# Decoder kernel on eight cores: a page's keys as one bank of 512 columns, the raw scores as one product of their own

## The chip, the cores and the metric

The kernel runs on the 8 cores of one Trainium2 chip, all with the same program and no exchange between them. The metric is device time in microseconds (us) of the slowest core; several runs are given by their median. The engines of a core are PE (matmul), ACT (scalar), DVE (vector), POOL and SP. Here POOL and SP mostly issue DMA transfers.

## The reference, cut to what matters

Two decoder layers run for a shared prompt of 256 tokens and for one sample token per core. A layer projects, runs four head groups (a state-space scan, an mLSTM, latent attention C, cross-attention D into a memory), gates them and projects back. The change touches the sample token's latent attention over 16 pages of 128 cached tokens:

```python
k_nope = rms_norm(jnp.einsum('bkr,rhd->bkhd', all_lat, lp['w_uk']), lp['kn_nope_g'])
s = (jnp.einsum('bqhd,bkhd->bhqk', qn, k_nope) + jnp.einsum('bqhr,bkr->bhqk', qr, k_rope)) * scale
p = jax.nn.softmax(s, axis=-1)
ctx = jnp.einsum('bhqk,bkc->bqhc', p, lat)
```

A cached token's latent has 256 numbers and each of the 4 heads takes 128 key numbers from it. Of the keys the kernel needs only the sum of squares per token and head (for the norm). The raw score is the latent times the "absorbed query", 4 vectors of 256 numbers, one for a head.

## The kernel before, in words

Each engine has one instruction stream per layer, in an order written out by hand; semaphores tie the streams together. For a layer, PE does the projections of all tokens, the prompt's attention and recurrences, and then the page stage: L1364 runs `page_keys(l, j)` for j = 0 to 15, with other small products put behind certain pages. After the stage come the output tiles (L1406 in layer 0, L1422 in layer 1), which are mixed with the small steps that end the sample's attention: `max_by_row`, `max_spread`, `context`, `by_feature`, `up_values`.

`page_keys` (L784) makes a page's keys in two halves of two heads. A half is two accumulating products, 260 columns wide for half 0 (4 of them are the absorbed query) and 256 wide for half 1, each half in its own bank of PSUM. With `KEY_SETS = 2` pages 0, 2, 4 ... share banks 0 and 1, pages 1, 3, 5 ... banks 2 and 3, so PE can't start page j before ACT has squared page j-2. In fp32 each product is two PE instructions, so a page is 8.

ACT's `square` (L1521) copies the 4 raw-score columns to `raws` and squares both halves into `sqd[j % 2]`. For page j it first waits for `key_sum` of page j-2 on DVE (L1932), which sums the squares per head. ACT's loop at L1842 also carries, in order: `decay` behind pages 0 and 1 (it waits for the sample's states from DMA), `rotary_rows` and `mem_exp` behind page 3, `prompt_squares` behind pages 4 and 5 (each waits for DVE's `gate_prompt`, L2013), `mem_probs_out` (L1567) behind page 6, `mem_context_rows` behind page 9, `ml_root` behind pages 11 to 14. DVE's loop at L2618 carries `update` behind pages 1 and 2, `gated` behind 3, `gate_prompt` behind 4 and 5, `mix_ml` ahead of pages 12 to 15, `mem_gated` behind 12.

On PE, `broadcast_rows` (L845) stands behind pages 0, 1 and 2; `rotary_turned` and `mem_probs_turned` behind 5; `mem_context` (L833), which waits for `mem_probs_out`, behind page 8; sums of a norm (L732) behind 9; `ml_sums` (L1360) behind 10 to 13; `mem_context_turned` behind 11. POOL's queue issues the gathers of the page latents, each held back by `k_mm`, the count of finished pages, and then the output weights.

After the pages ACT takes the root of the sums (`k_rs`), DVE's `softmax_max` (L1966) multiplies `raws` by it, adds the rotary scores out of bank 7 and takes a maximum.

Of the kernel before, what the change touches and what calls it, by code (L numbers as in the profile page):

```python
# [22 lines left out]
P = 128  # L23
# [11 lines left out]
HEADS = 4  # L35
# [93 lines left out]
(PRE, PRE_T, ROT, MEM_S, NQ, ROT_T, PX_T, PX_Y, PX_YT, MX_T, MX_B, CX, DEN, CR, UV, UV_T) = range(1, 17)  # L129
ROT_ROW, PX_EXP, PX_TC, PX_ROW = range(1, 5)  # L130
PRE_IN, PRE_ROW, PRE_OUT, PX_MAX, PX_INV, UV_ROW = range(1, 7)
# [11 lines left out]
KEY_SETS = 2  # L143
# [11 lines left out]
def build(nc, d):  # L155

    ctx = ExitStack()
    with ctx:
# [22 lines left out]
        wk = sb("wk", [P, 4, 260])  # L181
# [14 lines left out]
        vz = sb("padded_vectors", [P, 17, 32])  # L196
# [36 lines left out]
        ctx_z = vz[:, 9:17, :].rearrange("p (c h) n -> p c h n", c=2)  # L233
        ident = cst[:, K_ID:K_ID + P]
# [111 lines left out]
        sample_mm, sample_act, sample_dve = sig("sample_mm_steps", 16), sig("sample_act_steps", 4), sig("sample_dve_steps", 6)  # L346
# [16 lines left out]
        k_mm, k_sq, k_red = sig("key_mm", 2 * PAGES), sig("key_squares", 2 * PAGES), sig("key_sums", PAGES)  # L363
# [26 lines left out]
        def _(sp):  # L390
# [35 lines left out]
            for l in range(DEPTH):  # L426
# [9 lines left out]
                sp.dma_start(wk[:, :, 4:260], small[:, 0:1024].rearrange("p (a n) -> p a n", a=4)).then_inc(wsm_in.sem, 16)  # L436
# [80 lines left out]
        def _(pool):  # L517
# [53 lines left out]
            for l in range(DEPTH):  # L571
# [34 lines left out]
                for j in range(PAGES // 2, PAGES):  # L606
                    if 8 < j < 12:
                        pool.wait_ge(*fin_mm(l, j - 8))
                    if j >= 12:
                        pool.wait_ge(*k_mm(l, j - 11))  # L610
                    gather(latT[:, j, :], "latT", lat_rows[:, l, j:j + 1], latT_in[j // 4])
                pool.wait_ge(*fin_saved(l, 48))
                for j in range(PAGES):
                    pool.wait_ge(*k_mm(l, 2 * min(j + 2, PAGES)))
                    gather(latN[:, j, :], "lat", lat_rows[:, l, j:j + 1], latN_in)
# [8 lines left out]
        def _(pe):  # L624
# [261 lines left out]
            for l in range(DEPTH):  # L886
# [100 lines left out]
                def product(k):  # L987
# [9 lines left out]
                    for h in range(0 if k == 5 else 2):  # L997
                        if k < 5:
                            parts = [(uq[k - 3][:, h, i, 0:P], pt[:, CQ + i, :]) for i in range(Q_TILES)]
                        else:  # L1000
                            parts = [(wk[:, 2 * i + k - 6, 4 + h * P:4 + (h + 1) * P], pt[:, CKV + i, :]) for i in range(2)]
# [362 lines left out]
                for j in range(PAGES):  # L1364
# [13 lines left out]
                    if j == PX_YT_AT:  # L1378
                        mem_context_turned(l)

# [52 lines left out]
                if l == LAST:  # L1433
                    pe.wait_ge(*k_sq(l, 2 * PAGES - 2))
# [22 lines left out]
                pe.wait_ge(*k_sq(l, 2 * PAGES - 2))  # L1457
# [8 lines left out]
                pe.wait_ge(*k_sq(l, 2 * PAGES))  # L1466
# [16 lines left out]
        def _(act):  # L1483
# [128 lines left out]
            for l in range(DEPTH):  # L1612
# [229 lines left out]
                for j in range(PAGES):  # L1842
                    for half in range(2):
                        square(l, j, half)
# [37 lines left out]
        def _(dve):  # L1882
# [49 lines left out]
            def key_sum(l, j):  # L1932

                dve.wait_ge(*k_sq(l, 2 * j + 2))
# [31 lines left out]
            def softmax_max(l):  # L1966

                dve.wait_ge(*k_rs(l, 1))
                tt(prob[:, :, :], raws[:, :, :], ssq[:, :, :], ALU.mult)
                dve.drain()  # L1970
                dve.wait_ge(*sample_mm(l, ROT_T))
                for j in range(2):
                    to = prob[:, :, :].rearrange("p (s g j) h -> p j s g h", s=2, g=4)[:, j]
                    turned = ps[:, 7, j * P:(j + 1) * P].rearrange("p (g n) -> p g n", g=4)[:, :, 0:2 * HEADS]
                    tt(to, turned.rearrange("p g (s h) -> p s g h", s=2), to, ALU.add)
# [31 lines left out]

            def mem_gated(l, z):

                dve.wait_ge(*sample_mm(l, PX_YT))  # L2010
                tt(z, ps[:, 7, 384:512:32].rearrange("p (h b) -> p h b", b=NB), z, ALU.mult)
# [66 lines left out]
            for l in range(DEPTH):  # L2078
# [247 lines left out]
                def pre_outputs():  # L2326

                    dve.wait_ge(*sample_mm(l, PRE_T))
                    copy(wk[:, 0::2, 0:HEADS], ps[:, 6, 0:256].rearrange("p (c n) -> p c n", c=2)[:, :, 0:P:32]
# [288 lines left out]
                for j in range(PAGES):  # L2618
# [7 lines left out]
                    if j == PX_YT_AT + 1:  # L2626
                        mem_gated(l, zs[:, 12:16, zc])
# [280 lines left out]
```

## Time and profile before

| what | us |
|---|---|
| median of 3 runs | 624.31 (624.04 to 625.53) |
| the profiled execution | 620.9 |
| span of its slowest core, core 5 | 619.0 |
| spans of the other cores | 599.6 to 617.6 |

The profiled execution's own time is 1.9 us more than its longest span and 3.4 us under the median of the timed runs. A row of the chain of waits is one piece: start, length, engine and line. A row of the timeline is start, length, engine, line, operation, tiles, shapes, count, and in brackets the idle time ahead of it with what ended it. The last matmul of a row has its drain in the length, so start to start is read where rows follow each other.

### The profile page before, as it was taken

The page shows a single profiled execution, that of the slowest core. Times are in us where ns is not written, and L with a number is a line of the kernel's source. Part 1 is how long each engine was busy: PE and PEld are TensorE (multiplying, and loading weights), DVE is VectorE, ACT ScalarE, POOL GpSimd, SP SyncE. Part 2 cuts the span into 40 slices and gives each one's busy share as a digit, 9 for nine tenths or more (in the row PEclk, how much of TensorE's full clock was granted, in tenths as well). Part 3 has the DMA queues.
Part 4 walks back from the last instruction along what each step waited for, and adds up shares of the span by engine and source line. Part 5 has one row for each costly group of instructions (what it writes and reads, how often), then busy time and mean ns, then how long its engine had stood idle before and what let it go on. Part 6 is the DMA issues. An engine that isn't in the chain of part 4 may idle for free.

```text
span 619.0 us, 7850 instructions; the slowest of 8 cores (599.6 to 619.0 us)
## 1 busy us (share of the span) xinstructions
PE 573.8 (93%) x2977; PEld 434.6 (70%) x2977; DVE 243.0 (39%) x709; ACT 179.2 (29%) x411; POOL 140.8 (23%) x197
## 2 busy tenths in 40 slices
PE   4899999999999999998997999999989898987996
PEld 3688878667877686876785788887764446665842
DVE  3322476011126645467532121223663345234431
ACT  2011623022218432284620000022530452044521
POOL 1011111001302023145321111111400434254340
PEclk9899999999999999999999799999999999699899
DMA  8666694454224037373221545773995947594263
GB/s 177 212 178 192 170 311 127 156 210 138 92 69 124 2 100 195 112 211 79 77 77 30 175 139 166 277 223 120 251 311 186 312 160 260 151 340 149 78 196 135
DMA packets 31400, 103.22 MB, mean 167 GB/s; under 512 B 5582, under 2 KB 8446, under 8 KB 28802
## 3 DMA queue, kind: packets, MB, share of 16 engines
q0 software_dynamic: 19728, 71.32, 37.9%
q1 hardware_dynamic: 11058, 30.34, 15.7%
q10 hardware_dynamic: 576, 1.05, 0.5%
q8 instruction: 24, 0.39, 0.3%
q14 instruction: 14, 0.11, 0.1%
HBM read 97.57 MB, written 5.12 MB: 166 GB/s over the span
## 4 chain that ended last, share of the span: by engine, by line
PE 76%; DMA 12%; DVE 5%; ACT 2%; issue 2%; SPq 1%; DVEq 1%; ACTq 0%
PE ps L696 27%; PE ps L1406 9%; PE ps L793 5%; DMA ring<-in_weights 5%; PE ps L965 4%; PE ps L941 3%; DMA lat<-in_weights 3%; PE ps L655 2%; PE ps L1003 2%; PE ps L732 2%; DMA states<-in_mlC 2%; PE ps L1422 2%; PE ps L724 2%; DMA cst<-in_cst 1%; DMA xT<-in_xT 1%
## 5 line engine op out<-in xcount | busy, mean ns | idle before, releaser
L696 PE MATMUL ps<-uT,ring 128*128 128x257 f32 x832 | 188.3, 382 | 2.0 <-ACT pt L1636 1.1
L696 PEld LDWEIGHTS ps<-uT,ring 128*128 128x128 f32 x832 | 155.6, 190 | 29.2 <-issue 6.0
L522 POOL DMA_DIRECT2D ring<-in_weights x105 | 57.0, 545 | 395.4 <-PE ps L696 215.5
L793 PE MATMUL ps<-wk,lat 128*128 128x260 f32 (+1 forms) x256 | 62.6, 393 | 7.1 <-ACT QR L1529 5.5
L1406 PE MATMUL ps<-pt,ring 128*128 128x257 f32 x256 | 60.2, 394 | 5.6 <-DMA ring<-in_weights 5.2
L793 PEld LDWEIGHTS ps<-wk,lat 128*128 128x128 f32 x256 | 48.5, 195 | 18.6 <-ACT QR L1529 7.1
L1406 PEld LDWEIGHTS ps<-pt,ring 128*128 128x128 f32 x256 | 49.7, 197 | 14.6 <-DMA ring<-in_weights 5.6
L1488 ACT ACTIVATE scr<-ps,cst 128x514 f32<-128x514 f32 (+5 forms) x16 | 11.7, 734 | 110.0 <-PE ps L704 64.1
L577 POOL DMA_INDIRECT lat<-in_lat,lat_rows x32 | 31.1, 973 | 40.6 <-PE ps L793 30.4
L577 POOL DMA_INDIRECT lat<-in_latT,lat_rows x32 | 32.4, 1014 | 16.9 <-issue 7.9
L1622 ACT ACTIVATE pt<-ps 128x257 f32<-128x257 f32 x18 | 6.9, 384 | 89.3 <-PE ps L696 89.3
L2126 DVE SCALAR_TENSOR_TENSOR xc<-pt,par,xc 128x255 f32<-128x255 f32 (+2 forms) x72 | 28.9, 480 | 0.4
L2104 DVE COPY pt<-ps 128x257 f32<-128x257 f32 x15 | 6.4, 425 | 57.3 <-PE ps L696 57.3
L941 PE MATMUL ps<-lat 128*128 128x256 f32 x128 | 28.3, 381 | 0.0
L965 PE MATMUL ps<-lat 128*128 128x512 f32 x64 | 27.9, 593 | 0.5 <-DMA lat<-in_weights 0.5
L941 PEld LDWEIGHTS ps<-lat 128*128 128x128 f32 x128 | 24.1, 190 | 4.3 <-issue 1.1
L724 PE MATMUL ps<-xc,ring 128*128 128x257 f32 x64 | 18.9, 452 | 8.3 <-DVE xc L2053 7.4
L655 PE MATMUL ps<-ring,u_own 128*33 128x256 f32 x144 | 21.7, 439 | 2.0 <-ACT own_by_token L1632 1.0
L724 PEld LDWEIGHTS ps<-xc,ring 128*128 128x128 f32 x64 | 14.3, 231 | 12.4 <-DMA ring<-in_weights 9.1
L965 PEld LDWEIGHTS ps<-lat 128*128 128x128 f32 x64 | 12.1, 190 | 15.3 <-issue 14.8
L2118 DVE COPY pt<-ps 128x257 f32<-128x257 f32 x12 | 5.1, 426 | 35.9 <-PE ps L696 35.9
L2679 DVE TENSOR_TENSOR xT<-ps,xT 128x257 f32<-128x257 f32 x8 | 3.4, 426 | 38.6 <-PE ps L1406 38.6
(493 smaller groups left out, 751.3 us busy)
## 6 DMA issues: line engine op xcount, KB each, us to landing
ring<-in_weights POOLq DMA_DIRECT2D x104, 512.0 KB
lat<-in_weights SPq DMA_DIRECT2D x8, 1024.0 KB, 8.2
pt<-in_weights POOLq DMA_DIRECT2D x6, 1024.0 KB, 12.3
lat<-in_weights SPq DMA_DIRECT2D x4, 576.0 KB, 4.4
lat<-in_memT SPq DMA_DIRECT2D x2, 1024.0 KB, 8.8
wsm<-in_wsm SPq DMA_DIRECT2D x2, 1024.0 KB, 12.5
states<-gatescr SPq DMA_DIRECT2D x2, 1024.0 KB, 6.9
pt<-gatescr SPq DMA_DIRECT2D x4, 512.0 KB, 5.4
```

The source lines that it names most:

```text
L522: pool.dma_start(ring[:, at % 2, a * 1024:a * 1024 + wide], weights[:, a * 1024:a * 1024 + wide]).then_inc(slot_in[at % 2][a].sem, 16)
L577: pool.indirect_dma_start(out=to, out_offset=None, in_=d[table], in_offset=bass.IndirectOffsetOnAxis(ap=rows_, axis=0)).then_inc(done.sem, 16)
L655: last = mm(ps[g * GROUP:g * GROUP + OWN_N, FILL_BANK, 0:OWN_W], uo[:, at, :], w[:, k, g, :], start=at == 0, stop=at == KT - 1)
L696: last = mm(ps[:, bank, 0:T], w[:, k, :], u3[:, k, :], start=k == 0, stop=k == KT - 1)
L724: last = mm(ps[:, 2 + a, 0:T], w[:, a, k, :], xg[:, k, :], start=k == 0, stop=k == KT - 1)
L732: last = mm(ps[:, bank + i, 0:width], ones[0:n, :], t, start=j == 0, stop=j == len(group) - 1)
L793: last = mm(ps[:, 2 * (j % KEY_SETS) + half, 0:260 - first], latT[:, j, c * P:(c + 1) * P], wk[:, 2 * c + half, first:260], start=c == 0, ...
L941: last = mm(ps[:, 4 + c, h * MEM:(h + 1) * MEM], w[:, h, k, :], memn[:, k, :], start=k == 0, stop=k == KT - 1)
L965: last = mm(ps[:, 2 + m, :], memn[:, 4 * c + k, m * P:(m + 1) * P], w[:, k, :], start=c == 0 and k == 0, stop=c == 1 and k == 3)
L1003: last = mm(ps[:, bank + h, 0:T], w, x, start=i == 0, stop=i == len(parts) - 1)
L1406: last = mm(ps[:, c, 0:T], w[:, k, :], pt[:, Z + k, :], start=i == 0, stop=i == MIX_TILES - 1)
L2126: stt(xc[:, c, s:SEQ], pt[:, c, 0:SEQ - s], col(C_CW + j * CT + c), xc[:, c, s:SEQ], ALU.mult, ALU.add)
```

## The change

A page's keys become one bank: two accumulating products of 512 columns, with no absorbed query among them. `KEY_SETS` is 4, so page j waits for the squares of page j-4, and ACT squares a page in one instruction of 512; the per-page copy to `raws` goes. The absorbed query goes to `lat_z`, padded to 32 columns. Behind page 13 PE makes the raw scores of all 16 pages in 8 products (4 groups of 4 pages in 4 column groups of 32, two halves of the latent), in bank 7; it first waits for DVE's `mem_gated`. Behind page 14 ACT copies the 128 x 512 result to `rows`, and behind page 15 PE turns it back by four transposes. DVE copies the rotary scores out of bank 7 ahead of `mem_gated`, and `softmax_max` has one product and one sum in place of one product and two sums.

```diff
-KEY_SETS = 2
+KEY_SETS = 4
-        wk = sb("wk", [P, 4, 260])
+        wk = sb("wk", [P, 4, 256])
 def page_keys(l, j):
-                for half in range(2):
-                    if j >= KEY_SETS:
-                        pe.wait_ge(*k_sq(l, 2 * (j - KEY_SETS) + half + 1))
-                    first = 4 if half else 0
-                    for c in range(2):
-                        last = mm(ps[:, 2 * (j % KEY_SETS) + half, 0:260 - first], latT[:, j, c * P:(c + 1) * P],
-                                  wk[:, 2 * c + half, first:260], start=c == 0, stop=c == 1)
-                    last.then_inc(k_mm.sem, 1)
+                if j >= KEY_SETS:
+                    pe.wait_ge(*k_sq(l, j - KEY_SETS + 1))
+                for c in range(2):
+                    last = mm(ps[:, j % KEY_SETS, :], latT[:, j, c * P:(c + 1) * P],
+                              wk[:, 2 * c:2 * c + 2, :].rearrange("p a n -> p (a n)"), start=c == 0, stop=c == 1)
+                last.then_inc(k_mm.sem, 1)
+            def raw_scores(l):
+                pe.wait_ge(*sample_dve(l, PX_GATED))
+                for c in range(2):
+                    for g in range(4):
+                        last = mm(ps[32 * g:32 * (g + 1), 7, :], lat_z[:, c, :], latT[:, 4 * g:4 * g + 4, c * P:(c + 1) * P],
+                                  start=c == 0, stop=c == 1)
+                last.then_inc(sample_mm.sem, 1)
+            def raw_turned(l):
+                pe.wait_ge(*sample_act(l, RAW_ROW))
+                for i in range(4):
+                    last = nc.tensor.transpose(ps[:, 7, i * P:(i + 1) * P], raw_rows[:, i * P:(i + 1) * P], ident)
+                last.then_inc(sample_mm.sem, 1)
 PE, in and behind the loop over pages
+                    if j == RAW_AT:          # 13
+                        raw_scores(l)
+                raw_turned(l)
 ACT
-            def square(l, j, half):
-                first, bank = (0 if half else 4), 2 * (j % KEY_SETS) + half
-                act.wait_ge(*k_mm(l, 2 * j + half + 1))
-                if half == 0:
-                    fn(raws[:, j, :], ps[:, bank, 0:4], ACT.Copy)
-                    if j >= 2:
-                        act.wait_ge(*k_red(l, j - 1))
-                fn(sqd[j % 2][:, 256 * half:256 * half + 256], ps[:, bank, first:first + 256], ACT.Square
-                   ).then_inc(k_sq.sem, 1)
+            def square(l, j):
+                act.wait_ge(*k_mm(l, j + 1))
+                if j >= 2:
+                    act.wait_ge(*k_red(l, j - 1))
+                fn(sqd[j % 2], ps[:, j % KEY_SETS, :], ACT.Square).then_inc(k_sq.sem, 1)
+                    if j == RAW_AT + 1:
+                        act.wait_ge(*sample_mm(l, RAW))
+                        fn(raw_rows, ps[:, 7, :], ACT.Copy).then_inc(sample_act.sem, 1)
 DVE
 def softmax_max(l):
-                tt(prob[:, :, :], raws[:, :, :], ssq[:, :, :], ALU.mult)
+                dve.wait_ge(*sample_mm(l, RAW_T))
+                turned = ps[:, 7, :].rearrange("p (i g n) -> p g i n", i=4, g=4)[:, :, :, 0:HEADS]
+                tt(by_set(raws), turned, by_set(ssq), ALU.mult)
                 dve.drain()
-                for j in range(2):
-                    tt(to, turned.rearrange("p g (s h) -> p s g h", s=2), to, ALU.add)
+                tt(prob[:, :, :], raws[:, :, :], prob[:, :, :], ALU.add)
                     if j == PX_YT_AT + 1:    # 12
+                        rotary_scores(l)
                         mem_gated(l, zs[:, 12:16, zc])
```

POOL's and PE's other waits on `k_mm` and `k_sq` are counted in pages in place of halves; in layer 1 the first output tile waits for the squares of 14 pages in place of 15.

## Rows read from the trace of the kernel before

**Rows 1.** The page's head and its line of the engines.

```profile
span 619.0 us, 7850 instructions; the slowest of 8 cores (599.6 to 619.0 us)
PE 573.8 (93%) x2977; PEld 434.6 (70%) x2977; DVE 243.0 (39%) x709; ACT 179.2 (29%) x411; POOL 140.8 (23%) x197
```

**Rows 2.** The view of the cores, spans and granted clock.

```profile
core 5: 619.0 us, clock 0.979
...
core 7: 617.4 us, clock 0.983
```

**Rows 3.** The chain of waits, core 5, page stage of layer 0.

```profile
295.17 1.98 PE ps L793 x8
...
301.40 1.74 PE ps L793 x8
```

**Rows 4.** The chain of waits, core 5, page stage of layer 1.

```profile
546.49 12.36 DMA states<-in_mlC
...
595.19 0.38 PE ps L1385 x2
```

**Rows 5.** The timeline, core 5, layer 0.

```profile
282.19 5.38 PE L793 MATMUL ps<-wk,lat 128*128 128x260 f32 x24
...
291.52 2.01 PE L793 MATMUL ps<-wk,lat 128*128 128x260 f32 x8 [1.77 <-ACT QR L1529]
...
295.18 0.40 ACT L1567 ACTIVATE memory_probs<-ps 128x256 f32<-128x256 f32 x1
...
297.08 0.64 PE L833 MATMUL ps<-uT,memory_probs 128*32 128x128 f32 x16
...
311.98 0.39 ACT L1529 ACTIVATE btok<-ps 128x256 f32<-128x256 f32 x1 [0.41 <-PE ps L793]
...
313.79 2.47 PEld L1406 LDWEIGHTS ps<-pt,ring 128*128 128x128 f32 x12 [0.51 <-DVE pt L2616]
```

**Rows 6.** The timeline, core 5, layer 1.

```profile
559.59 1.02 PE L845 MATMUL ps<-rows,cst 128*128 128x512 f32 x2
...
572.09 5.43 PE L793 MATMUL ps<-wk,lat 128*128 128x260 f32 x16 [3.18 <-ACT QR L1529]
...
574.07 0.40 ACT L1567 ACTIVATE memory_probs<-ps 128x256 f32<-128x256 f32 x1
...
577.46 0.65 PE L833 MATMUL ps<-uT,memory_probs 128*32 128x128 f32 x16
```

**Rows 7.** The chain of waits, core 5: pieces with the prices of like products.

```profile
115.74 13.73 PE ps L965 x32
...
227.16 0.87 PE ps L1243 x8
...
325.50 1.86 PE ps L854 x32
```

**Rows 8.** The timeline, core 5: like operations on ACT.

```profile
270.85 0.58 ACT L1830 ACTIVATE lat<-ps 128x512 f32<-128x512 f32 x1
```

**Rows 9.** The timeline, PE or ACT of other cores: cores 0, 4, 6, 4, 7, 7.

```profile
290.70 5.68 PE L793 MATMUL ps<-wk,lat 128*128 128x260 f32 x16 [2.86 <-ACT QR L1529]
...
336.35 13.95 PE L1406 MATMUL ps<-pt,ring 128*128 128x257 f32 x63 [2.65 <-DMA ring<-in_weights]
...
337.41 8.90 PE L1406 MATMUL ps<-pt,ring 128*128 128x257 f32 x32 [2.74 <-DMA ring<-in_weights]
...
558.15 6.68 PE L793 MATMUL ps<-wk,lat 128*128 128x260 f32 x16 [3.79 <-ACT QR L1529]
...
572.84 0.40 ACT L1567 ACTIVATE memory_probs<-ps 128x256 f32<-128x256 f32 x1
...
574.84 0.64 PE L833 MATMUL ps<-uT,memory_probs 128*32 128x128 f32 x16
```

**Rows 10.** Busy time by stretch, core 5: stretch, PE, PEld, DVE, ACT, POOL, PEclk, DMA.

```profile
570.00:572.00 2.00, 0.00 (x0) 0.00 (x0) 1.08 (x5) 0.61 (x4) 0.25 (x1) 1.00 0.21 61
572.00:574.00 2.00, 1.91 (x5) 1.53 (x6) 0.89 (x2) 1.05 (x6) 0.69 (x1) 0.57 0.23 66
```

More of the change, by code:

```diff
@@ L126 @@
 MIX_EARLY = 12
-(PRE, PRE_T, ROT, MEM_S, NQ, ROT_T, PX_T, PX_Y, PX_YT, MX_T, MX_B, CX, DEN, CR, UV, UV_T) = range(1, 17)
-ROT_ROW, PX_EXP, PX_TC, PX_ROW = range(1, 5)
-PRE_IN, PRE_ROW, PRE_OUT, PX_MAX, PX_INV, UV_ROW = range(1, 7)
+(PRE, PRE_T, ROT, MEM_S, NQ, ROT_T, PX_T, PX_Y, PX_YT, RAW, RAW_T, MX_T, MX_B, CX, DEN, CR, UV, UV_T) = range(1, 19)
+ROT_ROW, PX_EXP, PX_TC, PX_ROW, RAW_ROW = range(1, 6)
+PRE_IN, PRE_ROW, PRE_OUT, PX_MAX, PX_INV, PX_GATED, UV_ROW = range(1, 8)
+RAW_AT = 13
 PX_T_AT, PX_Y_AT, PX_YT_AT = 5, 8, 11
@@ L195, in build @@
         wv = sb("wv", [P, NB, 4])
-        vz = sb("padded_vectors", [P, 17, 32])
+        vz = sb("padded_vectors", [P, 19, 32])
         row_r = sb("row_scores", [P, 256])
@@ L233, in build @@
         ctx_z = vz[:, 9:17, :].rearrange("p (c h) n -> p c h n", c=2)
+        lat_z = vz[:, 17:19, :]
+        raw_rows = rows[:, 0:512]
         ident = cst[:, K_ID:K_ID + P]
@@ L435, in _ @@
                 sp.wait_ge(*pj_mm(l, 5))
-                sp.dma_start(wk[:, :, 4:260], small[:, 0:1024].rearrange("p (a n) -> p a n", a=4)).then_inc(wsm_in.sem, 16)
+                sp.dma_start(wk[:, :, :], small[:, 0:1024].rearrange("p (a n) -> p a n", a=4)).then_inc(wsm_in.sem, 16)
                 sp.wait_ge(*pj_mm(l, 8))
@@ L609, in _ @@
                     if j >= 12:
-                        pool.wait_ge(*k_mm(l, j - 11))
+                        pool.wait_ge(*k_mm(l, (j - 10) // 2))
                     gather(latT[:, j, :], "latT", lat_rows[:, l, j:j + 1], latT_in[j // 4])
@@ L613, in _ @@
                 for j in range(PAGES):
-                    pool.wait_ge(*k_mm(l, 2 * min(j + 2, PAGES)))
+                    pool.wait_ge(*k_mm(l, min(j + 2, PAGES)))
                     gather(latN[:, j, :], "lat", lat_rows[:, l, j:j + 1], latN_in)
@@ L1000, in product @@
                         else:
-                            parts = [(wk[:, 2 * i + k - 6, 4 + h * P:4 + (h + 1) * P], pt[:, CKV + i, :]) for i in range(2)]
+                            parts = [(wk[:, 2 * i + k - 6, h * P:(h + 1) * P], pt[:, CKV + i, :]) for i in range(2)]
                         for i, (w, x) in enumerate(parts):
@@ L1433, in _ @@
                 if l == LAST:
-                    pe.wait_ge(*k_sq(l, 2 * PAGES - 2))
+                    pe.wait_ge(*k_sq(l, PAGES - 2))
                     pe.wait_ge(*mixed(l, 1))
@@ L1456, in _ @@
                 pe.wait_ge(*mixed(l, 1))
-                pe.wait_ge(*k_sq(l, 2 * PAGES - 2))
+                pe.wait_ge(*k_sq(l, PAGES - 1))
                 out_tile(0, 0, 0, 6)
@@ L1465, in _ @@
                 context(l)
-                pe.wait_ge(*k_sq(l, 2 * PAGES))
+                pe.wait_ge(*k_sq(l, PAGES))
                 out_tile(2, 2, 0, 2)
@@ L1842, in _ @@
                 for j in range(PAGES):
-                    for half in range(2):
-                        square(l, j, half)
+                    square(l, j)
                     if j < 2:
@@ L1932, in key_sum @@
             def key_sum(l, j):
-                dve.wait_ge(*k_sq(l, 2 * j + 2))
+                dve.wait_ge(*k_sq(l, j + 1))
                 red(ssq[:, j, :], sqd[j % 2].rearrange("p (h n) -> p h n", h=HEADS), AXX, ALU.add).then_inc(k_red.sem, 1)
@@ L2006, in mem_inverse, with rotary_scores @@
                 nc.vector.reciprocal(sm[:, 7:8], sm[:, 6:7]).then_inc(sample_dve.sem, 1)
+            def rotary_scores(l):
+                dve.wait_ge(*sample_mm(l, PX_YT))
+                for j in range(2):
+                    to = prob[:, :, :].rearrange("p (s g j) h -> p j s g h", s=2, g=4)[:, j]
+                    turned = ps[:, 7, j * P:(j + 1) * P].rearrange("p (g n) -> p g n", g=4)[:, :, 0:2 * HEADS]
+                    copy(to, turned.rearrange("p g (s h) -> p s g h", s=2))
             def mem_gated(l, z):
                 dve.wait_ge(*sample_mm(l, PX_YT))
-                tt(z, ps[:, 7, 384:512:32].rearrange("p (h b) -> p h b", b=NB), z, ALU.mult)
+                tt(z, ps[:, 7, 384:512:32].rearrange("p (h b) -> p h b", b=NB), z, ALU.mult).then_inc(sample_dve.sem, 1)
             def gate_prompt(l, at):
@@ L2328, in pre_outputs @@
                     dve.wait_ge(*sample_mm(l, PRE_T))
-                    copy(wk[:, 0::2, 0:HEADS], ps[:, 6, 0:256].rearrange("p (c n) -> p c n", c=2)[:, :, 0:P:32]
+                    copy(lat_z[:, :, 0:HEADS], ps[:, 6, 0:256].rearrange("p (c n) -> p c n", c=2)[:, :, 0:P:32]
                          ).then_inc(sample_dve.sem, 1)
```

8 lines of the change are left out of this document (3 added, 5 removed).

## The prediction

> **What bounds the kernel now.** The reader looks first at the page's head and engines: PE is busy for 93% of the span [rows 1], so a microsecond of PE work counts unless PE waits there anyway. The cores' view says which core to follow: core 5 sets the time, core 7 is 1.6 us behind [rows 2]; a gain on core 5 alone is worth no more than that. The sum is made on core 5, against its span of 619.0 us, with core 7 as a check; the profiled execution (620.9) is 1.9 us over that span and 3.4 under the median, and the difference that I find is put on the median.
>
> The change sits in the page stage, so the chain of waits is read there. In layer 0 it comes over ACT and DVE up to about 295 us, and from then on it is PE, page after page at 1.74 us, into the output tiles [rows 3]. In layer 1 the sample's states land late, by a transfer of 12.36 us [rows 4], and the chain again comes over ACT and DVE; PE takes it over at 572.09 [rows 6]. So the stage has two halves. In the first, PE waits for ACT and DVE and work taken off PE gains nothing; what gains is an earlier release of PE. In the second, each PE instruction added is paid in full.
>
> The timelines show the first half. In layer 0 PE runs pages 3 to 5 without a break, stands 1.77 us ahead of page 7 and again ahead of page 8, each time for ACT's squares two pages back, and only then does page 8 and `mem_context`, at 297.08. But the copy of the memory probabilities that `mem_context` needs had ended at 295.18 + 0.40 = 295.58 [rows 5]. In layer 1 the copy ends at 574.47 and `mem_context` starts at 577.46 [rows 6].
>
> **The change part by part.** *Four sets in place of two.* PE may be four pages ahead. In layer 0, pages 3 to 5 start at 282.19 [rows 5]. A page of 4 instructions of 512 columns costs 4 x 13.73/32 = 1.72 us [rows 7] against 1.74 [rows 3]. Pages 3 to 5 end at 287.34, four transposes at 0.87/8 = 0.11 each [rows 7] at 287.78, pages 6 to 8 at 292.93: all their squares are of pages done by then. PE then waits for the copy of the probabilities. ACT and DVE, which make that release, are hardly faster: their work between is `decay`, `update`, `gated`, `gate_prompt` and `prompt_squares`, all kept. A square of 512 costs about 0.58 [rows 8] and needs one issue in place of two; but it starts after the whole page, so the decay behind page 1 comes about 0.2 later (0.58 from the page's end in place of 0.39 [rows 5]). I take 0.05 later in all (bounds -0.1 and +0.2). `mem_context` starts at 295.75: **1.3 us gained in layer 0**. In layer 1 page 3 starts after the third broadcast, at 559.59 + 2 x 0.43 = 560.45 [rows 6]; the same sum gives pages 3 to 5 until 565.60, transposes until 566.04, pages 6 to 8 until 571.19, and then the wait until 574.6: **2.9 us gained** on core 5. On core 7 the copy ends at 573.24 and `mem_context` starts at 574.84 [rows 9]: only 1.5. There and in layer 0 the gain is little more than the page that PE did after the last square.
>
> *The wait is gathered in one place.* The idle time isn't removed, it stands in one piece ahead of `mem_context`: 292.93 to 295.75 is 2.8 us in layer 0, 571.19 to 574.6 is 3.4 in layer 1. What that does to the granted clock is the disputed term. In layer 1 before, after an idle 3.18 us, 16 instructions took 5.43 in place of 16 x 1.74/8 = 3.48 [rows 6]: 1.94 us lost, with the clock at 0.57 in that stretch, thus mostly at 1.2 of its 2.4 GHz [rows 10]. In layer 0 the two waits of core 5 were apart, and the page behind the second shows no such loss (1.98 with its drain [rows 3]). Other cores bound the case of 2.8 us: after 2.86 idle, 16 instructions took 5.68, and after 2.74, 32 took 8.90, so both lost about 2; after 2.65, 63 took 13.95, hardly more than at full rate [rows 9]. The price lies between 0 and 3.2 (6.68 for 16 after 3.79 idle [rows 9]). I take 1.94 in each layer, since 2.8 and 3.4 are nearest to the rows that lost. It is paid in full, as `mem_context`, page 9 and page 10 then run with nothing to hide them. The Trainium skill (TensorE: Matmul & The Clock Gate, "Loop structure matters more than you think") says that bursts of matmuls with a long wait between them run cold, and so speaks against collecting the waits; by it layer 0 loses the 1.94 too, by the row of 2.65 alone it would lose nothing and the whole sum would be 1.94 less.
>
> *Pages 9 to 15.* Seven pages at 0.024 less (4 columns and four instructions fewer): 0.17 per layer. The halved weight loads lie beside the products.
>
> *The raw product.* Eight products of 512 columns into four column groups stream as many columns (4096) as `context`, 16 of 256 in the same groups, which took 1.86 us [rows 7]. PE has no wait there: the chain is PE from page 9 on. **1.86 us in each layer.** Without any overlap it would be 16 x 13.73/32 = 6.87. It waits for `mem_gated`, now behind two small copies on DVE; as both follow page 12, and PE has page 13 and two sums still to do while DVE has one sum and these copies, I take 0 (bounds 0 and 0.58, a whole copy's length [rows 8]). Behind it stand pages 14 and 15, and behind those POOL's last gathers and the output weights, which go later with PE.
>
> *The copy on ACT and the turn.* ACT copies 128 x 512 (0.58 [rows 8]) between page 14's square and the last `ml_root`. Before, from the end of that square (311.98 + 0.39) to PE's first output tile, which waited for `mix_ml` behind that root, it was 1.42 us [rows 5]. After: 311.98 + 0.58 + 0.58 + 1.42 = 314.56, against 313.79: **0.77 later in layer 0**, and the four transposes (0.44) lie inside this wait. In layer 1 the roots are of 33 columns and PE starts its tiles about as late as the turn makes it (up to 0.44), but it then waits for the maximum at 595.19 [rows 4], whose way over page 15's square, sum and root is only about 0.1 longer; I take 0.15 (bounds 0 and 0.44). `softmax_max` trades three small instructions for two and a wait that is over: 0.
>
> *The rest.* The 16 copies to `raws` go from ACT, which waits for PE in the second half: 0. DVE's copies of the rotary scores are hidden behind PE's page. The loads, gathers and their queues keep their order.
>
> **Sum**, core 5: layer 0 -1.3 - 0.17 + 1.86 + 0.77 + 1.94 = +3.1; layer 1 -2.9 - 0.17 + 1.86 + 0.15 + 1.94 = +0.9. Together +4.0: 619.0 becomes 623.0. Core 7 by its own gain in layer 1: +3.1 + 2.3, 617.4 becomes 622.8. What follows in either layer is started by PE, weights included, so the shift goes through. The median becomes **628.3**.
>
> **Rivals.** *The clock falls in one layer only* on the slowest core: +4.0 - 1.9 = +2.1, 626.4. For it: the row of 2.65 without a loss. Against it: three cores lie close together, and the slowest counts.
> *The clock falls in neither:* +0.1, 624.4. For it: layer 0's idle time lies between rows that lost and one that didn't; against it: 3.18 idle in layer 1 lost.
> *The four sets win (faster).* One mechanism: PE, no longer held at pages 7 and 8, keeps the clock up, and the slow pages of before ahead of `mem_context` go. Where they fell there, `mem_context` came late: on core 5 in layer 1 by 2.9. If the slowest cores win 3.3 in both layers and nothing falls after, it is 2 x (-3.3 - 0.17 + 1.86) + 0.77 + 0.15 = -2.3, 622.0. It decides when the gains of both layers exceed 4.3 + 1.9. Against it: the copy on ACT sets the release, and core 7 gains 1.5.
> *The raw product doesn't overlap* as it says: 5.0 more in each layer, 638. Against it: `context`.
>
> **How the numbers follow.** Clock lost in both layers 0.63, in one 0.18, in neither 0.10, four sets win 0.06, no overlap 0.03. The measurement of this kernel can tell about 0.3%, 1.9 us. Slower by more than that: 0.63 + 0.03 + half of 0.18 = 0.75; within it 0.09 + 0.10 = 0.19; faster 0.06. The range goes down to the case with no fall, 624.4, and up to 3.2 of clock in both layers, 628.3 + 2.5 = 630.8.
>
> **What would show it.** In the changed profile: one idle stretch of 2.5 to 4 us on PE ahead of `mem_context` in each layer and none ahead of pages 3 to 8; `mem_context` about 0.15 us behind ACT's copy; the clock near 0.5 right after it and a page 9 of some 3.4 us; the raw product at 1.9 us; PE's first output tile in layer 0 waiting for `mix_ml`. Wrong if the clock stays up, if PE waits for `mem_gated`, or if ACT and DVE come to `mem_probs_out` much sooner.

## The result, and the profile after

| what | before | after |
|---|---|---|
| median of 15 runs each, us | 624.05 | 629.85 |
| ratio of after to before | | 1.0085, 95% interval 1.0053 to 1.0117 |
| profiled execution, us | 620.9 | 628.19 |
| span of its slowest core, us | 619.0 (core 5) | 626.4 (core 6) |

By the ratio the change makes the kernel slower by 0.85%, 5.3 us. The ratio leaves out the runs in a slower state (648 to 719 us), and so it isn't the quotient of the medians. The median after lies inside the predicted range and 1.6 us above the predicted 628.3.

The page's head, its line of the engines and its group of the page products answer to [rows 1]:

```profile
span 626.4 us, 7644 instructions; the slowest of 8 cores (605.4 to 626.4 us)
PE 577.0 (92%) x2889; PEld 411.0 (66%) x2889; DVE 243.4 (39%) x711; ACT 173.5 (28%) x349; POOL 141.5 (23%) x197
L794 PE MATMUL ps<-wk,lat 128*128 128x512 f32 x128 | 60.7, 609 | 0.8 <-ACT QR L1547 0.8
```

PE has 88 instructions fewer and is busy 3.2 us longer. ACT is busy 5.7 us less, which buys nothing by itself. The page products wait 0.8 us in all for ACT's squares: the waits at pages 7 and 8 are gone from there.

The view of the cores answers to [rows 2]. The two slowest are 0.8 us apart, and core 5, on which the sum was made, is one of them:

```profile
core 5: 625.6 us, clock 0.979
core 6: 626.4 us, clock 0.982
core 7: 621.3 us, clock 0.980
```

So the timeline of core 5 is read first. Layer 0, answering to [rows 5] (PE, and one row of ACT at 295.74):

```profile
273.60 1.96 PE L794 MATMUL ps<-wk,lat 128*128 128x512 f32 x4
...
282.73 5.31 PE L794 MATMUL ps<-wk,lat 128*128 128x512 f32 x12
...
288.31 5.32 PE L794 MATMUL ps<-wk,lat 128*128 128x512 f32 x12
295.74 0.38 ACT L1584 ACTIVATE memory_probs<-ps 128x256 f32<-128x256 f32 x1
296.26 0.65 PE L850 MATMUL ps<-uT,memory_probs 128*32 128x128 f32 x16 [2.64 <-ACT memory_probs L1584]
296.84 1.98 PE L794 MATMUL ps<-wk,lat 128*128 128x512 f32 x4
...
309.29 1.92 PE L803 MATMUL ps<-lat,padded_vectors 128*32 128x512 f32 x16
311.14 3.70 PE L794 MATMUL ps<-wk,lat 128*128 128x512 f32 x8
314.68 0.60 PE L811 MATMUL ps<-cst,rows 128*128 128x128 f32 x4
315.67 2.66 PE L1427 MATMUL ps<-pt,ring 128*128 128x257 f32 x11 [0.39 <-DVE pt L2642]
```

Pages 3 to 5 and 6 to 8 run as two unbroken groups of 12 instructions. Then PE stands for 2.64 us, until 0.14 us after ACT's copy. Page 9 behind it takes 1.98 with its drain, the full rate. The raw product takes 1.85 us from start to start, the turn stands behind page 15, and the first output tile still waits 0.39 us for DVE's `mix_ml`. Layer 1, answering to [rows 6]:

```profile
554.77 1.96 PE L794 MATMUL ps<-wk,lat 128*128 128x512 f32 x4
...
567.24 1.98 PE L794 MATMUL ps<-wk,lat 128*128 128x512 f32 x4 [1.06 <-ACT QR L1547]
570.09 0.44 PE L834 MATMUL ps<-cst,row_scores 128*128 128x128 f32 x2 [0.87 <-ACT row_probs L1578]
...
570.58 5.32 PE L794 MATMUL ps<-wk,lat 128*128 128x512 f32 x12
578.05 0.38 ACT L1584 ACTIVATE memory_probs<-ps 128x256 f32<-128x256 f32 x1
578.57 1.08 PE L850 MATMUL ps<-uT,memory_probs 128*32 128x128 f32 x16 [2.67 <-issue]
579.58 3.19 PE L794 MATMUL ps<-wk,lat 128*128 128x512 f32 x4
...
597.25 2.77 PE L1443 MATMUL ps<-ring,pt 128*33 128x512 f32 x12
```

Here the idle stretch is 2.67 us, almost the same length, but `mem_context` and page 9 run slowly. The windows of core 5 over this place (stretch, PE, PEld, DVE, ACT, POOL, PEclk, DMA) show the granted clock at its lower level, 1.2 of 2.4 GHz, and then up again:

```profile
577.00:579.00 2.00, 0.43 (x10) 0.46 (x14) 1.13 (x5) 1.65 (x7) 1.58 (x2) 0.90 0.52 167
579.00:581.00 2.00, 2.00 (x16) 1.03 (x7) 1.84 (x4) 0.59 (x3) 0.35 (x1) 0.50 0.87 267
581.00:583.00 2.00, 2.00 (x8) 0.92 (x6) 0.00 (x0) 0.20 (x1) 0.00 (x0) 0.74 0.09 37
```

On core 6 it is the other way round. Its chain of waits has the slow page in layer 0 (page 9 at 2.99 us, later pages at 1.72) and the usual 1.91 in layer 1:

```profile
297.52 2.99 PE ps L794 x4
...
302.26 1.72 PE ps L794 x4
...
311.05 1.85 PE ps L803 x16
...
317.37 2.87 PE ps L1427 x12
...
578.49 2.67 issue
581.16 0.65 PE ps L850 x16
581.80 1.91 PE ps L794 x4
```

All eight cores read the same way: PE stands 2.62 to 2.72 us ahead of `mem_context` in all 16 places (two layers on eight cores), and in 8 of them the clock falls, on every core of this execution in exactly one layer (layer 0 on cores 0, 1, 2, 3, 6; layer 1 on 4, 5, 7). The mean granted clock from `mem_context` to the first output tile is 0.86 to 0.92 in these 8 and 1.00 in the others. From the start of `mem_context` to the first output tile it is 19.41 us in layer 0 and 17.04 in layer 1 where the clock stays up, and 20.93 to 22.43 and 18.50 to 18.69 where it falls. So a fall costs 1.5 to 3.0 us, 1.8 on the mean of the eight.

The kernel before has falls as well, in another place. The mean granted clock from its first page to `mem_context` is 0.87 to 0.94 in 9 of 16 places (layer 0 on cores 0, 1, 3; layer 1 on 0, 2, 4, 5, 6, 7), and behind `mem_context` it is 0.99 or more everywhere; after has 0.99 or more everywhere ahead of `mem_context`. Pages 7 and 8 on core 1 of before, layer 0 (timeline):

```profile
287.64 3.26 PE L793 MATMUL ps<-wk,lat 128*128 128x260 f32 x8 [1.93 <-ACT QR L1529]
291.28 2.16 PE L793 MATMUL ps<-wk,lat 128*128 128x260 f32 x8 [0.39 <-ACT btok L1529]
```

Page 7 is slow behind a wait of 1.93 us, and the wait ahead of page 8 shrinks to 0.39; on core 2, which waits as long and keeps its clock, it is 1.64. `mem_context` comes 23.10 us behind the first page on core 1 and 22.92 on core 2. On cores 0 to 3 of before it comes 0.2 to 1.8 us later with a fall than without. So a fall ahead of `mem_context` can be taken up by the next wait, and one behind it is paid in full: in the profiled executions the change moves the falls more than it adds any (9 places before, 8 after).

**Where the 6.6 us of core 5 lie.** Before, its first pages and first output tile of layer 1 stood here (timeline of before; the other ends are in [rows 5, 6]):

```profile
273.14 1.99 PE L793 MATMUL ps<-wk,lat 128*128 128x260 f32 x8
...
550.83 1.99 PE L793 MATMUL ps<-wk,lat 128*128 128x260 f32 x8
...
592.26 2.77 PE L1422 MATMUL ps<-ring,pt 128*33 128x512 f32 x12
```

| stretch of core 5 | before, us | after, us | difference |
|---|---|---|---|
| up to the first page of layer 0 | 273.14 | 273.60 | +0.46 |
| first page to first output tile, layer 0 | 40.65 | 42.07 | +1.42 |
| from there to the first page of layer 1 | 237.04 | 239.10 | +2.06 |
| first page to first output tile, layer 1 | 41.43 | 42.48 | +1.05 |
| from there to the end | 26.74 | 28.35 | +1.61 |

The two page stages give 2.5 us of the 6.6. The last stretch is longer by two waits for the output weights, 0.95 + 0.47 us (timeline of after, core 5, end of layer 1):

```profile
614.96 1.91 PE L1443 MATMUL ps<-pt 128*33 128x512 f32 x8 [0.95 <-DMA pt<-in_weights]
617.34 1.91 PE L1443 MATMUL ps<-pt 128*33 128x512 f32 x8 [0.47 <-DMA pt<-in_weights]
```

Only cores 5 and 6 of after have them. The stretch between the stages differs from core to core of one execution by 9 to 20 us in every kernel (224 to 245 us), as PE waits there for weights and states. So the page stages are compared below by themselves, as the sum over both layers and the mean over the eight cores: 80.28 us before, 83.20 after, +2.9.

### The profile page after: what moved, and what is told of

It reads as the page before. It is cut to its first block, busy times and chain, and to the rows that moved or that the text cites. A ratio compares the mean times of both kernels' runs of the same rounds, so it can differ in the third digit from the quotient of the medians.

```text
span 626.4 us, 7644 instructions; the slowest of 8 cores (605.4 to 626.4 us)
## 1 busy us (share of the span) xinstructions
PE 577.0 (92%) x2889; PEld 411.0 (66%) x2889; DVE 243.4 (39%) x711; ACT 173.5 (28%) x349; POOL 141.5 (23%) x197
## 3 DMA queue, kind: packets, MB, share of 16 engines
q10 hardware_dynamic: 576, 1.05, 0.5%
## 4 chain that ended last, share of the span: by engine, by line
PE 73%; DMA 17%; DVE 4%; issue 2%; ACT 2%; DVEq 1%; SPq 1%; ACTq 0%; POOL 0%; POOLq 0%
PE ps L699 27%; PE ps L1427 9%; DMA ring<-in_weights 9%; PE ps L794 5%; PE ps L982 4%; PE ps L958 3%; DMA states<-in_mlC 3%; PE ps L658 2%; PE ps L735 2%; PE ps L1020 2%; DMA pt<-in_weights 2%; DMA xT<-in_xT 1%; PE ps L1443 1%; PE ps L1057 1%; DMA cst<-in_cst 1%
## 5 line engine op out<-in xcount | busy, mean ns | idle before, releaser
L794 PE MATMUL ps<-wk,lat 128*128 128x512 f32 x128 | 60.7, 609 | 0.8 <-ACT QR L1547 0.8
L794 PEld LDWEIGHTS ps<-wk,lat 128*128 128x128 f32 x128 | 23.7, 195 | 27.2 <-issue 25.1
L658 PE MATMUL ps<-ring,u_own 128*33 128x256 f32 x144 | 20.0, 410 | 6.8 <-DMA ring<-in_weights 5.8
L1954 DVE TENSOR_REDUCE ssq<-QR 128x4 f32<-128x512 f32 x16 | 11.0, 686 | 19.9 <-ACT QR L1547 17.7
```

The lines of the kernel that those rows point to most:

```text
L658: last = mm(ps[g * GROUP:g * GROUP + OWN_N, FILL_BANK, 0:OWN_W], uo[:, at, :], w[:, k, g, :], start=at == 0, stop=at == KT - 1)
L794: last = mm(ps[:, j % KEY_SETS, :], latT[:, j, c * P:(c + 1) * P], wk[:, 2 * c:2 * c + 2, :].rearrange("p a n -> p (a n)"), start=c == 0, ...
```

## The experiments

All ratios stand against the kernel before, run on the same chip. "Stages" is the mean length of the two page stages together, worked out as above from each profile; "to the tile" is `mem_context` to the first output tile, layer 0 and 1, where the clock stays up and no other wait comes in. "Low clock" counts the places (of 16) where the mean granted clock is below 0.96: first from the first page to `mem_context`, then from there to the first output tile.

| kernel | ratio, 95% interval | stages, us | to the tile, us | low clock ahead, behind |
|---|---|---|---|---|
| before | 1 | 80.28 | 16.71, 14.80 | 9, 0 |
| after | 1.0085 (1.0053 to 1.0117) | 83.20 | 19.41, 17.04 | 0, 8 |
| e1_no_raw | 0.9973 (0.9923 to 1.0023) | 77.73 | 16.87, 14.63 | 0, 10 |
| e2_two_sets | 1.0078 (1.0043 to 1.0113) | 84.38 | 19.41, 17.04 | 10, 0 |
| e3_mem9 | 0.9924 (0.9889 to 0.9959) | 77.13 | 17.70, 15.33 | 0, 0 |
| e4_raw_gap | 0.9949 (0.9904 to 0.9995) | 76.68 | 16.87, 15.08 | 0, 0 |
| e5_copy_early | 1.0051 (1.0011 to 1.0090) | 83.57 | 18.93, 17.05 | 2, 8 |
| e6_fill | 1.0017 (0.9980 to 1.0055) | 80.63 | 19.41, 17.04 | 0, 0 |
| e7_both | 0.9973 (0.9939 to 1.0007) | 75.93 | 15.16, 13.36 | 1, 1 |
| e8_mem9_copy | 0.9931 (0.9892 to 0.9970) | 77.24 | 17.21, 15.32 | 0, 0 |
| e9_mem9_no_raw | 0.9876 (0.9828 to 0.9923) | 72.55 | 15.15, 12.92 | 0, 0 |
| e10_mem9_again | 0.9983 (0.9946 to 1.0020) | 76.84 | 17.69, 15.33 | 0, 0 |

Before's late `mem_context` in layer 1 on cores 4 to 7 (26.0 to 28.7 us behind the first page, 22.8 to 23.3 on the others) is in its 80.28: its own slow page of [rows 6] lies ahead of `mem_context`, not behind it.

A measure that varies less than the slowest core is the mean of the eight core spans over the runs that the ratios use. It is 614.96 to 615.30 us for before in the three sets of runs behind the experiments, 617.58 for after, 620.76 with two sets, 616.24 with the filled wait, 611.85 and 612.98 for the two runs of `mem_context` behind page 9, and 611.94 for the raw product in the wait.

**The raw product left out.** `softmax_max` multiplies the root by itself in place of the raw scores, which are left out of the output.

```diff
-                    if j == RAW_AT:
-                        raw_scores(l)
-                raw_turned(l)
...
-                    if j == RAW_AT + 1:
-                        act.wait_ge(*sample_mm(l, RAW))
-                        fn(raw_rows, ps[:, 7, :], ACT.Copy).then_inc(sample_act.sem, 1)
...
-                tt(by_set(raws), turned, by_set(ssq), ALU.mult)
+                tt(by_set(raws), by_set(ssq), by_set(ssq), ALU.mult)
```

> The raw scores are left out: no raw product, no copy, no turn (softmax_max multiplies the root by itself in their place); the four sets and the one-bank keys stay. If the raw product and its copy are paid in full: from mem_context to the first output tile about 16.5 us in layer 0 and 14.7 in layer 1 where the clock stays up (19.4 and 17.0 with them), the one idle stretch of 2.6 us ahead of mem_context stays, and with about 2 us of slow clock the time is within 1 us of the kernel before (ratio 0.999). If the slow clock costs nothing: 2.8 us faster than before (0.995). If the raw product lies beside other work: as the changed kernel (1.0085).

The stages become 5.5 us shorter than after's although the clock still falls, in 10 of 16 places and on cores 0, 2, 6 and 7 in both layers. The stretch to the tile gives the price where it stays up: 19.41 - 16.87 = 2.54 us in layer 0, 17.04 - 14.63 = 2.41 in layer 1. The idle stretch ahead of `mem_context` stays (1.45 to 3.53 us, mostly 2.6), so it belongs to the pages, not to the raw product.

**Two sets again**, in banks 0 and 2. ACT reads the same banks, and in layer 1 the first output tile waits for 15 squares in place of 14; all else is as in after.

```diff
-KEY_SETS = 4
+KEY_SETS = 2
...
-                    last = mm(ps[:, j % KEY_SETS, :], latT[:, j, c * P:(c + 1) * P],
+                    last = mm(ps[:, 2 * (j % KEY_SETS), :], latT[:, j, c * P:(c + 1) * P],
```

> KEY_SETS back to 2 (banks 0 and 2), everything else as changed. If the four sets only gather the waits and lose to the clock what they win: mem_context comes 1.4 us later after the stage's first page in layer 0, no slow page behind it, 19.4 us from there to the output tiles on every core, and the time is no worse than the changed kernel's: about 4 us over before (1.007). If the earlier mem_context is a net win: about 3 us slower than the changed kernel (1.013).

The waits part again, and behind `mem_context` the clock stays up. The timeline of core 5 of this kernel, layer 0:

```profile
295.84 1.98 PE L794 MATMUL ps<-wk,lat 128*128 128x512 f32 x4 [2.28 <-ACT QR L1547]
299.36 1.95 PE L794 MATMUL ps<-wk,lat 128*128 128x512 f32 x4 [1.53 <-ACT btok L1547]
301.25 0.64 PE L850 MATMUL ps<-uT,memory_probs 128*32 128x128 f32 x16
301.82 1.98 PE L794 MATMUL ps<-wk,lat 128*128 128x512 f32 x4
```

2.28 and 1.53 us of waiting, 3.8 in all and more than the 2.64 of after, with one page between, cost no clock on this core: all pages take 1.98 or less. Core 0 of the same execution stands as long ahead of page 7, and there the clock falls (0.53 from 291 to 293 us):

```profile
289.44 5.47 PE L794 MATMUL ps<-wk,lat 128*128 128x512 f32 x8 [2.27 <-ACT QR L1547]
```

Pages 7 and 8 take 5.47 us and the second wait is gone, but `mem_context` comes 22.95 us behind the first page, as on cores 1 and 2, which keep their clock. With two sets the clock so falls in 10 of 16 places, no less often than with four; what differs is that a wait behind the fall can take up the loss.

On the mean `mem_context` comes 1.9 us later than after's in layer 0 and 1.0 in layer 1. The four sets gain these 2.9 us, and after's falls take back 1.8 of them. The ratio is that of after within the intervals; the mean core span is 3.2 us longer.

**`mem_context` behind page 9** in place of page 8, so that page 9 stands in the wait. Run twice, on two chips.

```diff
-                    if j == PX_Y_AT:
+                    if j == PX_Y_AT + 1:
                         mem_context(l)
```

> mem_context on PE goes behind page 9, so a page is done inside the wait. It starts at the same time after the first page, with under 1.2 us idle ahead of it. If the wait and the slow clock behind it are both paid: from mem_context to the output tiles 17.7 us in layer 0 and 15.3 in layer 1 on every core, no stretch of slow clock there, 5 us less than the changed kernel, so equal to before (1.000). If the slow clock costs nothing: 3.4 us less (1.003). If ACT and DVE set the second half: no gain (1.0085).

The timeline of core 5 of the first run, layer 0:

```profile
292.59 7.03 PE L794 MATMUL ps<-wk,lat 128*128 128x512 f32 x16
300.53 0.64 PE L850 MATMUL ps<-uT,memory_probs 128*32 128x128 f32 x16 [0.91 <-ACT memory_probs L1584]
...
311.84 1.92 PE L803 MATMUL ps<-lat,padded_vectors 128*32 128x512 f32 x16
...
318.23 2.00 PE L1427 MATMUL ps<-pt,ring 128*128 128x257 f32 x8 [0.40 <-DVE pt L2642]
```

Four pages in a row, 0.91 us of waiting left, and on no core is the stretch to the tile more than 0.23 us over that of the others. The stretch to the tile falls by the 1.71 us of a page, the stages by 6.1 us with the clock: 1.71 x 2 = 3.4 from the filled wait, 1.8 from the falls, and the rest from a `mem_context` that comes 0.9 us earlier in layer 1, which the edit doesn't explain.

> The kernel with mem_context behind page 9 once more, for its time on another chip beside the two above: ratio 0.992 as measured, between 0.989 and 0.996, and no slow stretch behind mem_context on any core.

The second run has the same stages to 0.3 us and no low clock, but its ratio, 0.9983 against 0.9924, lies outside the first run's interval and outside the range that was expected; the interval of the second includes 1. The slowest core's time varies more than the interval of one run says, though each stretch repeats. Both runs have a mean core span below before's, by 3.1 and 2.3 us.

**The raw product in the wait**, ahead of `mem_context`, into bank 4; ACT copies it behind page 7's iteration, and the sums at page 9 wait for that copy.

```diff
                     if j == PX_Y_AT:
+                        raw_scores(l)
                         mem_context(l)
...
-                    if j == RAW_AT:
-                        raw_scores(l)
```

> The raw product goes ahead of mem_context, into bank 4, and ACT copies it behind page 7's work, so that it fills the wait and the copy no longer stands in front of the last root. If the raw product's place is what costs: under 1 us idle ahead of mem_context, which starts at the same time; from there to the output tiles 16.6 us in layer 0 and 14.9 in layer 1, no slow clock, 6 to 7 us less than the changed kernel and 1 to 2 less than before (0.997). If the gain is eaten (the last latents land late, or the sums behind page 9 wait for ACT's copy): mem_context later by what that takes, and no better than before (1.000 or more).

The stretch to the tile in layer 0 is 16.87, exactly that of the kernel without the raw product: there the raw product, its copy and its turn cost nothing. In layer 1 15.08 against 14.63 leaves the turn; on cores 4 to 7 it is 15.28 to 15.80, as the sums behind page 9 wait there for ACT's copy (0.46 us on core 5). The stages are 76.68.

**ACT's copy ahead of page 14's square** in place of behind it.

```diff
                 for j in range(PAGES):
+                    if j == RAW_AT + 1:
+                        act.wait_ge(*sample_mm(l, RAW))
+                        fn(raw_rows, ps[:, 7, :], ACT.Copy).then_inc(sample_act.sem, 1)
                     square(l, j)
...
-                    if j == RAW_AT + 1:
-                        act.wait_ge(*sample_mm(l, RAW))
-                        fn(raw_rows, ps[:, 7, :], ACT.Copy).then_inc(sample_act.sem, 1)
```

> As changed, but ACT copies the raw product ahead of page 14's square, where it waits for page 14 anyway, and no longer between that square and the last root. If the copy ahead of the root is what holds PE at the first output tile: in layer 0 from mem_context to the output tiles about 18.7 us in place of 19.41 where the clock stays up, in layer 1 about 16.9 in place of 17.04; the whole 0.8 us less (1.007). If the turn itself holds PE: unchanged, 19.4 and 17.0.

18.93 against 19.41 in layer 0 (0.48 gained), 17.05 against 17.04 in layer 1. The clock falls behind the wait in 6 places, on core 3 in both layers. In two more, cores 0 and 1 in layer 1, the granted clock is 0.81 from the first page to the output tiles, ahead of the wait as well as behind it, so that these are no falls of the kind above. The ratio can't be told from after's within the intervals.

**The wait filled with work nobody reads**: after, plus a second raw product into bank 4 ahead of `mem_context`, behind the waits for the last latents and the new states; the result is not used.

```diff
                     if j == PX_Y_AT:
+                        pe.wait_ge(*latT_in[3](l, 16 * 4))
+                        pe.wait_ge(*st_new(l, 1))
+                        for c in range(2):
+                            for g in range(4):
+                                mm(ps[32 * g:32 * (g + 1), 4, :], lat_z[:, c, :], latT[:, 4 * g:4 * g + 4, c * P:(c + 1) * P],
+                                   start=c == 0, stop=c == 1)
                         mem_context(l)
```

> As changed, with a second raw product whose result nobody reads put into PE's wait ahead of mem_context: 16 instructions more per layer. If the slow clock comes from the idle stretch: under 1 us idle there, no slow page behind it on any core, 19.41 and 17.04 us from mem_context to the output tiles on all cores, and the kernel with more work is 1 to 3 us faster than the changed one (1.005). If the slow clock has another cause: the same slow pages on about half of the cores, and no gain (1.0085); if the work isn't hidden there: 3.7 us slower (1.0145).

The timeline of core 6 of this kernel, layer 0:

```profile
291.45 5.32 PE L794 MATMUL ps<-wk,lat 128*128 128x512 f32 x12
296.70 1.92 PE L1398 MATMUL ps<-lat,padded_vectors 128*32 128x512 f32 x16
299.39 0.65 PE L850 MATMUL ps<-uT,memory_probs 128*32 128x128 f32 x16 [0.77 <-ACT memory_probs L1590]
299.96 1.98 PE L794 MATMUL ps<-wk,lat 128*128 128x512 f32 x4
```

32 instructions more over both layers, and the stages are 2.6 us shorter than after's. The stretch to the tile is 19.41 in layer 0 on all eight cores and 17.04 in layer 1 on seven, 17.73 on the eighth. No fall is left. So the idle stretch is what the falls need: with the same wait, filled, all of them go. Of the 2.57 us between 83.20 and 80.63 the falls are 1.8; the rest lies ahead of `mem_context`, which comes 0.9 us earlier behind the first page in layer 1, and is not the clock's.

**Both: the raw product in the wait and `mem_context` behind page 9.**

```diff
                     if j == PX_Y_AT:
-                        mem_context(l)
+                        raw_scores(l)
+                    if j == PX_Y_AT + 1:
+                        mem_context(l)
...
-                    if j == RAW_AT:
-                        raw_scores(l)
```

> The raw product in the wait behind page 8, and mem_context behind page 9. If both moves add: no idle time ahead of mem_context, no slow clock; from the stage's first page to the output tiles 0.8 us less in each layer than with the raw product alone in the wait, about 1.5 us less than that kernel and 3 to 4 less than before (0.994). If the sums behind page 9 then wait for mem_context and ACT's copy: no better than that kernel (0.995 to 0.997).

PE now has no wait ahead of `mem_context`, and the stages are the shortest with the full computation, 75.93 us, but hardly below 76.68. On core 5 the gain of layer 1 goes into a new wait, that of the sums for ACT's copy of the raw scores, with slow products behind it (chain of waits, layer 1):

```profile
579.09 0.57 PE ps L851 x16
579.66 1.30 issue
580.96 1.08 PE ps L735 x8
582.04 2.44 PE ps L794 x4
```

There the stretch to the tile is 16.41. Cores 0 to 3 have 13.36, and cores 4, 6 and 7, with such a wait but no fall, 14.26 to 14.71. The ratio is no better than that of either edit.

**`mem_context` behind page 9 and the copy early.**

```diff
-                    if j == PX_Y_AT:
+                    if j == PX_Y_AT + 1:
                         mem_context(l)
...
+                    if j == RAW_AT + 1:
+                        act.wait_ge(*sample_mm(l, RAW))
+                        fn(raw_rows, ps[:, 7, :], ACT.Copy).then_inc(sample_act.sem, 1)
                     square(l, j)
...
-                    if j == RAW_AT + 1:
-                        act.wait_ge(*sample_mm(l, RAW))
-                        fn(raw_rows, ps[:, 7, :], ACT.Copy).then_inc(sample_act.sem, 1)
```

> Both edits at once: mem_context behind page 9, ACT's copy of the raw product ahead of page 14's square. If the two act in different places, layer 0's stretch from mem_context to the first output tile goes from the 17.70 us of mem_context behind page 9 to about 17.2 (the 0.48 that the early copy alone saved), layer 1 stays at 15.33, and the ratio to the kernel before is about 0.991 to 0.993. If the copy is no longer the last release there, nothing changes from 17.70.

17.21 and 15.32, as the two edits add up; in layer 0 the first tile follows the turn without a wait. At 0.9931 it can't be told from the edit of `mem_context` alone. Its whole interval lies below 1, so this version beats both kernels in its run.

**`mem_context` behind page 9, and no raw product.** The raw scores are again left out of the output.

```diff
-                    if j == PX_Y_AT:
+                    if j == PX_Y_AT + 1:
                         mem_context(l)
...
-                    if j == RAW_AT:
-                        raw_scores(l)
-                raw_turned(l)
```

> mem_context behind page 9, and the raw product, its copy and its turn left out, so the raw scores are left out of the output. What is left of the change is the one bank a page and the four sets, with no long idle stretch on PE. If the raw product with its copy and turn is paid in full, the stretch from mem_context to the first output tile is about 15.2 us in layer 0 and 12.9 in layer 1 (2.5 and 2.4 less than with it), and the time is 4 to 5 us below that of mem_context behind page 9, ratio 0.984 to 0.987. Rival: the slowest core waits for something else by then (output weights, or the sample's states), and the ratio stays near 0.992.

15.15 and 12.92: the raw product, its copy and its turn cost 2.54 + 2.41 = 4.95 us when nothing hides them. The same is seen at the end: over the runs that the ratios use, the mean of the eight core spans is 608.06 us here and 612.98 for `mem_context` behind page 9 with the raw product, 4.92 apart.

## Why the prediction was right or wrong

**The four sets** did what the sum said. `mem_context` was placed 22.61 us behind the first page in layer 0 and 23.77 in layer 1; core 5 shows 22.66 and 23.80. The gains are 1.28 and 2.83, against 1.3 and 2.9. The idle time in one piece was shown in both layers, 2.64 and 2.67; the 3.4 for layer 1 was too long, as PE also waited 1.06 us ahead of page 5 and 0.87 ahead of the transposes of the probabilities. "None ahead of pages 3 to 8" so held in layer 0 only.

**The clock is the step that failed.** The prediction had it fall in both layers on the slowest core, for 1.94 us each. On core 5 it stayed up in layer 0, as on core 6 in layer 1; what happened on every core is the rival with a fall in one layer, to which it gave 0.18. Its price was in order: 1.64 on core 5, 1.8 on the mean, 3.0 at most. The argument chose between a row at 2.65 without a loss and rows at 2.74 and 2.86 with one [rows 9], as if the length of the wait decided; the runs show equal lengths of 2.62 to 2.72 going either way. The even chance for each layer, as one row of each kind suggested, would have made one fall the likeliest case. The other premise, that waits which stand apart keep the clock, was read from layer 0 of core 5 alone: cores 1 and 3 of the same trace lost it behind 1.93 us, and the two sets lost it in 10 of 16 places. What gathering the wait does is that nothing behind the fall hides it, and "paid in full" was right. That an idle stretch has to be there holds too: filled with 16 unread instructions a layer or with page 9, no fall is left. The rule of the Trainium skill (TensorE: Matmul & The Clock Gate, "Loop structure matters more than you think"), that bursts of matmuls with a long wait between them run cold, agrees with the 8 places that lost; 8 others with a wait of the same length did not.

**The raw product** at 1.86 was measured at 1.85, with no wait for `mem_gated`; the rival without overlap is out. **The tail** was sized too small. From `mem_context` to the tile the sum had added 1.86 + 0.77 - 0.17 = 2.46 in layer 0 and 1.86 + 0.15 - 0.17 = 1.84 in layer 1; it is 2.70 and 2.24. In layer 1 PE doesn't wait ahead of its tiles, so the turn is paid in full: 2.41 - 1.85 = 0.56 in place of 0.15, over the upper bound of 0.44. In layer 0 the copy with the turn costs 2.54 - 1.85 = 0.69, and the kernel without them is still 0.16 above before: the square of page 14 ends 0.19 later behind its page's start, as the sum had it, but the page starts only 0.03 earlier behind `mem_context` (12.93 against 12.96), not the 0.12 that five pages at 0.024 make.

**On core 5** the two stages were predicted at +3.1 and +0.9 and came out at +1.42 and +1.05. In layer 1 a clock 0.3 cheaper and a tail 0.4 dearer cancel; in layer 0 the 1.94 didn't come. The case "falls in neither" was +0.1; the filled kernel, which is that case, has stages 0.35 us above before, and the ratio 1.0017.

**The end** is nearer to 628.3 than the stages are. They explain 2.5 us on core 5 and 2.9 on the mean, and the ratio says 5.3 (3.3 to 7.3). The mean core span, 617.58, is 2.3 to 2.6 above those of before in the experiments, about what the stages say; what is left belongs to the slowest core. The slowest core of after also waits longer between the stages and for the last output weights, 3.7 us together on core 5. "The shift goes through" left that out. Whether these waits come from the change or from how the cores' transfers met in this execution was not settled: other kernels show such a spread between the stages too, and no experiment moved the weights' issue alone. So the predicted time was met in part by a clock loss counted once too often standing in for transfers that weren't counted.

**The faster rival** needed the gains of both layers to exceed 6.2 us; they are 1.28 + 2.83 = 4.1 on core 5. With page 9, the raw product or both moved into the wait the kernel was faster than before in three runs of five (0.9924, 0.9931, 0.9949), and not clear of it in the other two (0.9973, 0.9983).

## What to carry to other kernels

When more buffers let an engine run ahead, its waits don't go, they gather in front of the next dependency. Ask at once which independent work can be issued there: one page moved into that place shortened the stages by 6.1 us, the new product by 6.5, and the four sets by themselves (84.38 to 83.20) by 1.2. Some 1.8 us of the first two are falls that went. A wait on PE may cost its clock on top, whether it stands alone or in two parts, and equal waits went both ways; count it with a chance for each place, not as a yes or no, and look whether a later wait takes up the loss. Compare stretches that start and end on the same instruction on every core: where neither a wait nor the clock changes them, they repeat to hundredths of a microsecond, while the slowest core's time varies by several.

## What the runs showed of the hardware that was not expected

With idle stretches of 2.62 to 2.72 us ahead of the same instruction, the granted clock fell in 8 of 16 places, in one layer of every core. Without the raw product it fell in 10 of 16, on four cores in both layers. What decides it is open.

Work that nobody reads made the kernel faster: 32 more PE instructions of 512 columns, and the ratio to before was 1.0017 in place of 1.0085, the page stages from 83.20 to 80.63 us, 1.8 us of it from falls that went.

A fall of the clock can cost nothing. With two sets, behind waits of 2.27 and 2.28 us, core 0 lost its clock and core 5 kept it; on core 0 the slow pages filled the next wait, and `mem_context` came 22.95 us behind the first page, as on the neighbours that kept it. Behind `mem_context` the cheapest fall of after cost 1.5 us, and the cheapest without the raw product 1.4.
